# Filling tiles spread over sixteen prompt steps, and the recurrence's preparation and loads rearranged, in a hybrid decoder step

### Which function is being tuned?

```python
y_a = gb * conv3(gc * xin)                        # short convolution
# RWKV-7, per head, one step:
S = S * w_t + (S @ a_t) b_t^T + v_t k_t^T ;  y_t = S @ r_t
#   w = exp(-exp(-0.5) * sigmoid(w0 + ...)),  a = sigmoid(a0 + ...)
#   kk = k*k_k / |k*k_k|,  k = k*(1 + (a-1)*k_a),  (a_t, b_t) = (-kk, kk*a)
# differential attention: softmax(map 1) - lam * softmax(map 2), then @ v, then a norm
merged = sig(g_a)*(y_a @ Wa) + sig(g_b)*(y_b @ Wb) + sig(g_c)*(y_c @ Wc)
```

### Which lines change?

- Prompt attention: filling goes over all 16 steps: every third step (0, 3, ..., 15) has a whole tile, the others half a tile. The next tile's split stands in the steps in which a tile begins, its copy out where it ends. SyncE's list is woven with the filling tiles, and the table of distances is loaded behind the first two tiles. The conv rows are transposed before the last turn, into another PSUM bank. GpSimd stages one head, does its convolution, then the other.
- Recurrence, preparation: kp, kk x a and the r part of AR are made by VectorE; the scaling of lw goes into the `scale` of ScalarE's exponentials; the first level of `TT` goes to VectorE, in the loop over the grams.
- Recurrence, loads: the first block's low-rank weights are issued by SyncE before the tables; the two state loads and the three low-rank loads of the next block are issued by ScalarE one by one, behind its copy `yo{w}` of windows 1 to 5.
- Recurrence, tail: `from_states` goes to a tile of its own, `carried`, and the wait for the store goes.

```diff
@@ fill_queue
             self.fill_store(sp, k, stage, self.gates_d[:, first + k, :])
+            yield
@@ prompt_attention
-        fills_at = lambda m: m + 1 if 0 <= m < fills - 1 else None
+        begins_at = lambda m: m // 3 * 2 + 1 + (m % 3 > 0) if m % 3 < 2 else None
+        ends_at = lambda m: m // 3 * 2 + 1 + (m % 3 > 0) if m % 3 != 1 else None
...
-                sp.dma_start(alibi[:].rearrange("p h t -> p (h t)"), io["alibi_prompt"]).then_inc(tables, 16)
                 queue = self.fill_queue(sp, l, 0, fills, stage)
                 next(queue)
+                sp.dma_start(alibi[:].rearrange("p h t -> p (h t)"), io["alibi_prompt"]).then_inc(tables, 16)
...
+                for k in range(fills):
+                    if k == fills - 1:
+                        A.wait(sp, "conv_rows")
...                        (the two conv stores)
+                    next(queue)
+                    if k in (1, 4):
+                        page += self.page_numbers(sp, k // 3, pool_n)
+                    if k == fills - 3:
+                        Gt.wait(sp, "conv1", HC // 2 - 1)
+                        for t, pg in zip(first_keys, page):
...                            (one key load each)
@@ TensorE
-                        if fills_at(t * NU + u) is not None:
-                            for _ in range(2 * KD):
-                                next(fill)
+                        for _ in range(KD if (t * NU + u) % 3 else 2 * KD):
+                            next(fill)
+                        if t * NU + u == 2 * NU - 1:
+                            Gt.wait(pe, "conv1", t)
+                            Vt.wait(pe, f"scaled{u - 1}", t)
...                            (four transposes of the conv rows, then "conv_rows")
@@ ScalarE and VectorE
-                        k = fills_at(t * NU + u)
+                        k = begins_at(t * NU + u)
...
+                        if ends_at(t * NU + u) is not None:
+                            self.fill_out(act, ends_at(t * NU + u), stage)
@@ recurrence, SyncE
+                G.wait(sp, "wa")
+                for i in range(3):
+                    low_rank(sp, 0, i)
@@ recurrence, ScalarE
-                    if p + 1 < CB:
-                        low_rank(p + 1)
                     Vt.wait(act, "cum", p)
-                    act.activation(pin[:], cum[:], ACT.Exp)
+                    At.did(act.activation(pin[:], cum[:], ACT.Exp, scale=cmul), "pin")
...                    (pinv and pprev likewise; gg behind them)
-                    for r, hf in zip(heads, range(2)):
-                        act.dma_start(Bb[r, 0:NB, :], st[...]).then_inc(sload, 16)
...
+                        elif w in (1, 2):
+                            if w == 1:
+                                At.own(act)
+                            r, hf = heads[w - 1], w - 1
+                            act.dma_start(Bb[r, 0:NB, :], st[...]).then_inc(sload, 16)
+                        elif w in (3, 4, 5) and p + 1 < CB:
+                            low_rank(act, p + 1, w - 3)
...
-                    act.wait_ge(store, p * 64 + 96)
-                    At.did(act.activation(so[:], D[0][:, 0, 0:W], ACT.Copy), "from_states")
+                    At.did(act.activation(carried[:], D[0][:, 0, 0:W], ACT.Copy), "from_states")
@@ recurrence, VectorE
-                    Vt.did(dve.tensor_scalar(lw[:], lw[:], cmul, None, ALU.mult))
                     Vt.did(dve.tensor_tensor_scan(cum[:], carry[:], lw[:], 0.0, ALU.mult, ALU.add), "cum")
+                    Vt.did(dve.tensor_scalar(kp[:], a[:], v0("k_a"), omka[:, ds(p, 1)], ALU.mult, ALU.add))
                     Vt.did(dve.tensor_tensor(lw[:], cum[:], lw[:], ALU.subtract), "before")
+                    Vt.did(dve.tensor_tensor(kp[:], kp[:], zr(1), ALU.mult), "kp")
                     Vt.did(dve.tensor_tensor(kk[:], kk[:], sq[:], ALU.mult), "kkn")
                     Vt.did(dve.scalar_tensor_tensor(tmp[:], kp[:], v0("r_k"), zr(0), ALU.mult, ALU.mult), "rkr")
+                    Vt.did(dve.tensor_tensor(AR[:, :, W:], zr(0)..., win(pin[:]), ALU.mult), "r")
...                    (Kb, then AR)
+                    Vt.did(dve.tensor_tensor(a[:], kk[:], a[:], ALU.mult))
...                    (Bb, bonus; then in the loop over the grams)
+                        if w % GW == GW - 1:
+                            g = w // GW
+                            Vt.did(dve.tensor_tensor(TT[:, grp(g), :], GM[:, grp(g), 0, 0:W], lev[:, 0:1, :]..., ALU.mult))
+                            Vt.did(dve.tensor_tensor(TT[:, grp(g), :], TT[:, grp(g), :], eye[:]..., ALU.add), f"tt0_{g}")
@@ recurrence, GpSimd
-                    (kp in two operations, kk x a, the r part of AR, the two operations of TT for each g)
```

More of the change, by code:

```diff
@@ L1066, in _ @@
                             scores(u + 2)
-                        if fills_at(t * NU + u) is not None:
-                            for _ in range(2 * KD):
-                                next(fill)
+                        for _ in range(KD if (t * NU + u) % 3 else 2 * KD):
[3 more added lines that the diff above has]
+                            Vt.wait(pe, f"scaled{u - 1}", t)
+                            for c in range(CB):
+                                tr = pe.transpose(self.E[0][0:18, 0, c * P:(c + 1) * P], last[:, c, :], self.ident[:])
+                            Q.did(tr, "conv_rows")
                         Vt.wait(pe, f"attn{u}", t)
@@ L1080, in _ @@
                 Qt.end(HC // 2)
[L1081 to L1085, removed]
             @block.scalar
@@ L1121, in _ @@
                             out(u - 1)
+                        if t * NU + u == 2 * NU - 1:
+                            Q.wait(act, "conv_rows")
+                            A.did(act.activation(rows_out[:], self.E[0][0:18, 0, :], ACT.Copy), "conv_rows")
                         Qt.wait(act, f"turn{u}", t)
@@ L1124, in _ @@
                         At.did(act.activation(attn_t[u % 2][:, 0:keys(u)], turn_bank[:, 0:keys(u)], ACT.Copy), f"turned{u}")
-                        if k is not None:
-                            self.fill_out(act, k, stage)
+                        if ends_at(t * NU + u) is not None:
+                            self.fill_out(act, ends_at(t * NU + u), stage)
                     out(NU - 1)
                 At.end(HC // 2)
-                At.wait(act, f"out{NU - 1}", HC // 2 - 1)
-                A.did(act.activation(self.junk[:, 14:15], self.eps[:, 0:1], ACT.Copy), "outs")
-                Q.wait(act, "conv_rows")
-                A.own(act)
-                A.did(act.activation(rows_out[:], self.D[0][0:18, 1, :], ACT.Copy), "conv_rows")
             @block.vector
@@ L1599, in recurrence @@
         S = [tile(f"S{i}", [P, W]) for i in range(2)]
-        SP, Xs, Us, so = (tile(n, [P, W]) for n in ("SP", "Xs", "Us", "so"))
+        SP, Xs, Us, so, carried = (tile(n, [P, W]) for n in ("SP", "Xs", "Us", "so", "carried"))
         omka = tile("omka", [P, CB])
@@ L1626, in _ @@
                 queue = self.fill_queue(sp, l, first, fills, stage)
-                next(queue)
-                next(queue)
+                for _ in range(fills + 2):
+                    next(queue)
                 sp.wait_ge(store, 64 * CB + 64)
@@ L1842, in _ @@
                     At.did(act.activation(sq[:], pprev[:], ACT.Exp, scale=-0.5), "rss")
+                    Vt.wait(act, "cum", p)
+                    At.own(act)
+                    At.did(act.activation(pin[:], cum[:], ACT.Exp, scale=cmul), "pin")
+                    At.own(act)
+                    At.did(act.activation(pinv[:], cum[:], ACT.Exp, scale=-cmul), "pinv")
+                    Vt.wait(act, "before", p)
+                    At.own(act)
+                    At.did(act.activation(pprev[:], lw[:], ACT.Exp, scale=cmul), "pprev")
                     Qt.wait(act, "g", p)
@@ L1845, in _ @@
                     At.did(act.activation(two(gg[:]), E[0][:, :, 0:NH], ACT.Copy), "gg")
-                    if p + 1 < CB:
-                        low_rank(p + 1)
-                    Vt.wait(act, "cum", p)
-                    act.activation(pin[:], cum[:], ACT.Exp)
-                    At.own(act)
-                    At.did(act.activation(pinv[:], cum[:], ACT.Exp, scale=-1.0), "pinv")
-                    Vt.wait(act, "before", p)
-                    At.own(act)
-                    At.did(act.activation(pprev[:], lw[:], ACT.Exp), "pprev")
                     for w in range(NW):
@@ L1934, in _ @@
                     self.fill_lo(dve, k)
+                V.own(dve)
                 def next_lo(k):
@@ L1975, in _ @@
                         Vt.did(dve.tensor_tensor(GM[:, w], gram_bank(w).rearrange("p (i n) -> p i n", i=2), m, ALU.mult), f"gm{w}")
+                        if w % GW == GW - 1:
+                            g = w // GW
+                            Vt.own(dve)
+                            Vt.did(dve.tensor_tensor(TT[:, grp(g), :], GM[:, grp(g), 0, 0:W],
```

(4 more changed lines are left out.)

97 lines of the change are left out of this document (35 added, 62 removed).

### Where does the old version spend its time?

The page is one execution under the profiler, slowest core; times in us unless marked ns, Lnnn a source line. Parts: engine busy times, 40 slices in busy tenths (PEclk is TensorE's granted clock), DMA queues, the critical chain, the costliest instruction groups (busy, mean ns, idle before and its releaser), DMA issues. The chain is left out here.

```text
span 3887.9 us, 79988 instructions
## 1 busy us (share of the span) xinstructions
PE 3584.7 (92%) x32860; PEld 3390.5 (87%) x32860; DVE 1692.3 (44%) x2463; ACT 1169.3 (30%) x1831; POOL 368.4 (9%) x559
## 2 busy tenths in 40 slices
PE   6999899978899989999999998997898998999997
PEld 6999899857877779999999998986687777999997
DVE  4434433544544455434443344244443444544344
ACT  3222322332333333222332223233323333332222
POOL 0000003300233300000000000033003331000000
PEclk9999999988999999999999999998999998999998
DMA  2232233274211153222222322333721111522222
GB/s 81 79 88 80 77 95 106 70 274 135 61 34 34 28 161 91 83 81 81 76 86 77 90 74 73 105 108 114 277 76 48 38 41 58 155 82 77 86 79 69
DMA packets 524936, 352.91 MB, mean 91 GB/s; under 512 B 33314, under 2 KB 474572, under 8 KB 523954
## 3 DMA queue, kind: packets, MB, share of 16 engines
q1 hardware_dynamic: 503214, 342.64, 28.8%
q10 hardware_dynamic: 21508, 7.28, 0.8%
HBM read 321.34 MB, written 28.51 MB: 90 GB/s over the span
## 5 line engine op out<-in xcount | busy, mean ns | idle before, releaser
L660 PE MATMUL dense<-h_hi,whi 128*128 128x288 f32 x4032 | 1201.4, 298 | 36.0 <-DVE h_lo L378 17.1
L661 PE MATMUL dense<-h_lo,whi 128*128 128x288 f32 x4032 | 1193.7, 296 | 0.0
L662 PE MATMUL dense<-h_hi,wlo 128*128 128x288 f32 x4032 | 1189.5, 295 | 0.0
L644 DVE TENSOR_TENSOR wlo<-raw,whi 128x1024 fp32r<-128x1024 f32 (+1 forms) x444 | 518.1, 1167 | 1193.9 <-ACT whi L640 1193.9
L640 ACT ACTIVATE whi<-raw 128x1024 fp32r<-128x1024 f32 (+1 forms) x444 | 450.6, 1015 | 1202.6 <-PE dense L662 1136.2
L660 PEld LDWEIGHTS dense<-h_hi,whi 128*128 128x128 f32 x4032 | 759.7, 188 | 41.6 <-issue 23.3
L662 PEld LDWEIGHTS dense<-h_hi,wlo 128*128 128x128 f32 x4032 | 763.4, 189 | 0.0
L661 PEld LDWEIGHTS dense<-h_lo,whi 128*128 128x128 f32 x4032 | 761.4, 189 | 0.2
L660 PE MATMUL dense<-ffn_a_hi,whi 128*128 128x288 f32 x1408 | 416.8, 296 | 0.0
L661 PE MATMUL dense<-ffn_a_lo,whi 128*128 128x288 f32 x1408 | 415.4, 295 | 0.0
L662 PE MATMUL dense<-ffn_a_hi,wlo 128*128 128x288 f32 x1408 | 413.9, 294 | 0.0
(11 more groups left out here) (338 smaller groups left out, 4830.3 us busy)
## 6 DMA issues: line engine op xcount, KB each, us to landing
raw<-in_w_in_dram SPq DMA_DIRECT2D x124, 512.0 KB, 3.9
raw<-in_ffn_w_gate_dram SPq DMA_DIRECT2D x88, 512.0 KB, 3.8
raw<-in_ffn_w_up_dram SPq DMA_DIRECT2D x88, 512.0 KB, 3.8
page<-in_cache_v_dram SPq DMA_DIRECT2D x128, 256.0 KB, 5.4
raw<-in_ffn_w_down_dram SPq DMA_DIRECT2D x64, 384.0 KB, 3.4
page<-in_cache_k_dram SPq DMA_DIRECT2D x96, 256.0 KB, 4.0
raw<-in_ffn_w_down_dram SPq DMA_DIRECT2D x64, 320.0 KB, 3.1
merge_gate<-gates_scratch SPq DMA_DIRECT2D x16, 864.0 KB, 5.2
```

Of the source, the lines that this page charges most:

```text
L644: dve.tensor_tensor(self.wlo[s][:, 0:n, :], self.raw[s][:, 0:n, :], self.whi[s][:, 0:n, :].bitcast(F32), ALU.subtract)\
L660: pe.matmul(o, w_hi, hi[:, c, t], start=(first and c == 0), stop=False)
L661: pe.matmul(o, w_hi, lo[:, c, t], start=False, stop=False)
L662: mm = pe.matmul(o, w_lo, hi[:, c, t], start=False, stop=(last and c == chunks - 1))
```

### How fast was the old version?

| | us |
|---|---|
| median of 3 runs | 3881.36 |
| lowest, highest | 3879.97, 3885.74 |
| the profiled execution | 3889.69 |
| its span, first to last instruction | 3887.9 |
| mean granted clock of TensorE | 0.961 |

### What was expected?

TensorE, busy 92% of the span, was taken as the bound, so gains needed its waits or slow-clock time to go. 33 + 19 + 7.8 + 15.5 + 5 = 80 us off 3881.4 gave 3801 us, range 3783 to 3838.

### What happened to the run time?

The kernel now needs 1.8% less time.

The changed kernel takes 3816.8 us (median of 4 runs, 3810.6 to 3817.7), the kernel before 3883.55 beside it (4 runs): the ratio is 0.9823, 95% interval 0.9811 to 0.9835. Five more runs of it (e5) gave 3815.8 and 0.9813 (0.9798 to 0.9828). All runs together have medians of 3887.9 (34 runs, 3878.5 to 3895.0) and 3816.6 us (9 runs, 3810.6 to 3821.3): 71 us less. The two profiled executions are 79.1 us apart, 3889.69 and 3810.61; the second is the fastest of its nine. Forecast were 80 us off and 3801 us, with 3788 to 3812 as the likeliest case's own range: the sum agrees with the two profiles. The median lies outside that own range and inside the whole one, 3783 to 3838.

What follows compares the result with a forecast made beforehand.

Steps and rivals of the forecast that it cites:

- the likeliest case: The forecast itself, all terms summed: 3801 us, own range 3788 to 3812, chance 0.65.
- Filling over all steps: Prompt attention: filling tiles spread over all sixteen steps save 11 us per layer, bounds 5 and 12.
- The stage's ends: Prompt attention: earlier first split saves 2.4 us, shorter end 3.2 us, per layer; bounds 0 to 2.8 and 2 to 4.
- Preparation: Recurrence before the grams: GpSimd operations moved to VectorE bring the grams sooner, 1.6 us a block, bounds 0.5 and 2.
- First level and turn: Recurrence, first inversion turn: VectorE's first level and state loads moved away save 1.0 us a block, bounds 0.3 and 1.2.
- Loads along the chain: Recurrence chain: five issues behind ScalarE copies cost 0.2 us a block, bounds 0 and 1.5.
- the slower rival: Recurrence chain: single issues idle TensorE and its clock falls, windows +1.7 us, 109 us lost, 3910 us; chance 0.03.
- Start of the stage: Recurrence start: factors sooner, tables and tile loads 1.7 us later; net nothing, bounds -1 and +1 us per layer.
- Carried tile: Recurrence, last window: the copy's wait for a store goes, 5.2 + 2.6 = 7.8 us.
- Clock: Recurrence: five slow tails fast again, 15.5 us, bounds 0 and 18.6; gram stretches regain 5 of 11.8 us.
- the clock doesn't come back: Rival, recurrence: clock drops belong to thin chain products, not waits; gain 60 us, 3822 us; chance 0.18.
- Profile to median: Whole kernel: the profiled execution's distance to the median of the runs, 8.3 us, is kept.

Runs made afterwards that it cites:

- e5: The changed kernel itself once more, no edit: 3815.8 us, ratio 0.9813.
- e11: Changed kernel with prompt attention's filling as before, one whole tile in each of the first eleven steps, none in the last five: 3826.9 us, ratio 0.9853.
- e7: Changed kernel with state loads behind the last gram mask and factor loads behind the gate's copy, as before: 3828.9 us, ratio 0.9839.
- e8: Changed kernel with SyncE issuing two weight tiles first and VectorE making block 0's ssmax ahead of the table wait and splits: 3806.0 us, ratio 0.9786.
- e3: Kernel before with one edit, the carried state copied to a tile of its own: 3868.0 us, ratio 0.9943.
- e4: Changed kernel with the carried state copied to the final state's tile again, behind the wait for its store: 3839.3 us, ratio 0.9880.
- e10: Kernel before with only preparation on VectorE, first low-rank weights issued by SyncE, gate's copy with its loads behind the exponentials: 3872.5 us, ratio 0.9956.

### Why was the prediction right, and where it wasn't?

The direction and most of the mechanisms hold, and so does the sum, but the sum by luck in part: one term had the wrong sign, others were too large or too small, the clock came back further than taken, and the distance to the median wasn't a constant. By the prediction's steps, in the first pair of profiles:

- **Filling over all steps**, 11 per layer: 9.6 in layer 0 (124.9 to 115.3 us), 10.6 in layer 1. The distribution's own price is less, 6 to 7 by e11 (with its slow first tile taken off). The other 3 to 4 us came with the rest of the new prompt attention, which e11 keeps: 1.3 us behind the last turn, and 2.0 between the first and the last turn, which is no more than the old stages differ by there (110.5 to 112.7 us). Which edit gave them is open.
- **The stage's ends**, 2.4 and 3.2: 2.8 and 2.9. Not foreseen: 2.5 and 1.5 us of clock in the first tile. Together 17.7 per layer, 35.4 for 33; on e5's profile 14.3 and 15.1, so the 33 was 3.6 too many in that execution and 2.4 too few in the first. The term's least, 12, isn't the sum of its parts' lower bounds, 2 x (5 + 0 + 2) = 14.
- **Preparation**, 1.6 a block: 1.8 in the six blocks that are not first, nothing in the two that are (-0.5 together). 10.2 us for 12.8.
- **First level and turn**, 1.0 a block: this step failed. Its two operations were priced behind the last mask only, but two of the three pairs stand between masks that TensorE waits for. It costs 0.8 us a block, and the state loads' way out of the turn gives 0.8 (e7). The pieces, with the grams before taken at full clock, 8 x 7.55: 66.5 - 60.4 = 6.1 lost, 173.0 - 169.8 = 3.2 gained, so -2.9 us where 8 had been forecast. The prediction's own caveat, stretching beside GpSimd's mask, came true (0.63 us for 0.36, GpSimd's mask 0.76 for 0.59, in all 24 places), and its bound of 0.3 for the least gain was too high all the same.
- **Loads along the chain**, 0.2 a block: 0.1 us late at the first state load and nothing at the second, so 0.1 a block (25.79 us for 25.71 in e7); no window at the slow clock, so the slower rival had nothing. The 4 us given as the least gain of the recurrence leaves out this term's own upper bound of 1.5.
- **Start of the stage**, 0, bounds -1 and +1 per layer: waits of 8.9 us for 6.0 before, and no gain of preparation in block 0. e8 has the price of the two orders, SyncE's issues and VectorE's queue: 9.7 us. Only the transfers had been followed there, not VectorE's queue behind them.
- **Carried tile**, 7.8: 8.3 by itself (e3's chains); together with the loads along the chain 7.2, where 7.8 - 1.6 = 6.2 had been forecast.
- **Clock**, 15.5 + 5: 18.3 + 11.8, all that was to be had. The waits were the cause of the slow tails (e3, e4, the 112 tails), and the idleness in front of the grams that of the slow grams (e10 and the count there). Taking less than half for the grams was caution; "the clock doesn't come back" is refuted. The Trainium skill's rule (page "TensorE: Matmul & The Clock Gate", section "What's actually happening"), that the same work can meet the gate differently, agrees with the 17 tails in 44 that stayed fast behind a wait.
- **Profile to median.** 35.4 + 10.2 - 2.9 + 7.2 + 18.3 + 11.8 = 80.0, and -0.9 in the other stages: 79.1 for 80. The errors of the terms cancelled. The 8.3 us kept between profile and median were the spread of one execution and a median of three runs (3881.4) that lay 6.5 us under the one of 34; and the usual execution of the changed kernel takes 6 us more than its first profile, which had both first tiles of prompt attention at full clock. 3887.9 - 80 = 3808 would still have been 9 us too fast.

### What carries over to other kernels?

An operation moved to the engine that feeds TensorE is priced between all of that engine's deliveries, not behind the last one. Where a stretch of short products is slow after a wait of a microsecond, count the stretch to the wait: a tile of its own for 8 us of waiting brought 22. Compare a gain of 1 or 2% with several executions on either side, as single ones differ by 0.4%, and where loads and engines' queues are reordered, follow both at the start of the stage.

### What did the runs show of the hardware that was not expected?

In these profiles a tail's clock fell behind a wait in some executions and not in others, and never without one: after 0.4 to 2.6 us of waiting 27 of 44 tails ran at 0.60 to 0.70, the other 17 and all 68 without a wait at full clock. A filling tile after 2.33 us of idleness took 6.49 us at 1.00 in one execution and 7.97 at 0.79 in another of the same kernel. An issue of the same two small loads or stores takes ScalarE 1.2 us in one block and up to 2.5 in another. GpSimd's mask and VectorE's addition stretch each other, 0.59 to 0.76 and 0.36 to 0.63 us, where they meet.
